# One 512-column matmul for the rounded operand and its rest, with the halves added on VectorE

## The chip, the cores and the metric

The kernel runs on one core of one Trainium2 chip. The metric is the device time of one execution in microseconds (us), as the median of several runs. A profile of one further execution records every instruction; its span runs from the first instruction to the last.

## The reference

One layer of a decoder trunk over 256 tokens of width 2048 in float32, then a last norm. Attention has 16 heads of width 128 in three kinds (sliding window, blocks, differential), whose q, k and v come from one product; a mixture of 32 experts picks two for each token; a gated embedding closes the layer.

```python
u = rms_norm(h, g_mix);  proj = u @ w_in             # 5120 columns: q, k, v of all heads
h = h + concat(ya, yb, yc) @ w_out                   # three kinds of attention, 2048 x 2048
h = h + hier_moe(rms_norm(h, g_ffn), ...)            # top group, then top 2 of its 8 experts
h = h + sigmoid(rms_norm(h, g_ple) @ w_gate) * (p @ w_proj)
return rms_norm(h, g_final)
```

## The kernel before

Everything is held transposed: features on the 128 partitions, the 256 tokens along the free axis. The three dense products (`w_in`, `w_out`, `w_gate`) run in a rounded float32 format, in three terms. A weight block W (128 output columns by all 2048 rows, 1 MB) is split into its rounded value `hi` and the rest `lo`, and the operand U likewise into `uhi` and `ulo` (`yhi`, `ylo` for the attention's output, `ghi`, `glo` for the gate). The product is hi·uhi + hi·ulo + lo·uhi. Each term is 16 matmuls (k = 0 to 15) of a 128 by 128 weight tile with 256 columns of the operand, and all 48 add up in one PSUM bank's columns 0 to 255.

There are 40 blocks of `w_in` (`N_PROJ`; the list `PROJ` says for each whether it is a q, k or v), 16 of `w_out` (to block 55) and 16 of `w_gate`. The order on each engine is written by hand as a loop over steps j, one block to a step, and semaphores tie the engines together:

- SyncE (SP) loads the blocks, and later the experts' weights, into a ring of 16 slots. A slot is refilled when TensorE has used it.
- ScalarE (ACT) makes `hi` of block j+3 in step j (`split_hi`, line 646).
- VectorE (DVE) makes `lo` of block j+2 in step j (`split_lo`, line 820).
- TensorE (PE) runs the head's attention pieces that are due in step j, then the block (`project`, lines 1228 to 1230; `out_heads`, lines 1301 to 1303; `gate`, line 1493).

After a block, its 256 columns are copied out of the bank. In `w_in` ACT does that for q and v (`take_block`, line 664) and DVE for k (`take_k`, lines 871 and 874). Two banks alternate, so block n may start only when block n-2 has been taken (`qv_free`). DVE also adds each `w_out` block to the residual stream `h` (`add_out`, line 953), which `route` (line 1311) on PE waits for, and does the softmax of each head (`softmax_in`, `softmax_out`, lines 884 to 915): PE transposes the probabilities of a head (`transpose_probs`, line 1273) one step after its logits.

The gate stage has 16 blocks c. The first three run interleaved, while `ghi` and `glo` are still being made. From c = 3 on each block is 16 matmuls hi·ghi, 16 hi·glo, 16 lo·ghi in this order. Inside block 4, behind the hi·ghi pass, PE spreads the norm's factor over the partitions (`spread_rstd(1)`, line 1245), and DVE copies it to `rbc` (line 852). Only then can DVE work through the blocks in order: scale (line 1149), after c = 2 to 12 the `lo` of block c+3 (line 820), then, behind ACT's sigmoid, two more products and sums (lines 1153, 1154).

Between the `w_out` blocks and the gate lie the routing and eight rounds of four experts, which stream 400 MB of weights from HBM.

## Time and profile before

| | us |
|---|---|
| Median of 3 runs | 1426.28 |
| Lowest and highest | 1425.48, 1427.89 |
| The profiled execution | 1427.74 |
| Its span, first to last instruction | 1425.9 |

The profiled execution's time is 1.84 us above its span, and 1.46 us above the median of the runs. PE is busy 1089.2 us of the span (76%), DVE 483.6 (34%), ACT 287.5 (20%), GpSimd (POOL) 89.1 (6%). A matmul's end is modelled in these records, so the distance from one start to the next says more than its duration.

### The profile page before, as it was taken

The numbers are of one execution on the slowest core, as the hardware profiler recorded it, in microseconds if no ns is written. First come the engines' busy times: TensorE is split into PE (matmuls) and PEld (weight loads), VectorE is DVE, ScalarE is ACT, GpSimd is POOL, SyncE is SP. The second block draws the span as 40 slices with busy tenths as digits, with TensorE's granted clock in tenths as the row PEclk, the third lists the DMA queues.
The fourth block names the chain that finished last, engine by engine and source line by source line (L and its number), as shares of the span: only waits on it lengthen the run. The fifth ranks groups of instructions, "written<-read, shape, count | busy, mean of one in ns | idle before, by whom it ended". The sixth has DMA issues, their size and how long they took to land.

```text
span 1425.9 us, 22686 instructions
## 1 busy us (share of the span) xinstructions
PE 1089.2 (76%) x9906; PEld 778.5 (55%) x9906; DVE 483.6 (34%) x822; ACT 287.5 (20%) x480; POOL 89.1 (6%) x85
## 2 busy tenths in 40 slices
PE   8999999999996775586485566568558657656996
PEld 7999999999953442252252233225225224313996
DVE  7766675444321210131031021113013103112874
ACT  6444454433211000000000000000000000003561
POOL 3100000044300000000000000000000000000111
PEclk9999999999999987797899798879779779979997
DMA  9844544566589999999999999999999999999521
GB/s 353 307 159 156 176 168 156 192 246 250 202 343 432 430 426 428 434 431 428 428 435 430 430 429 429 434 431 434 424 431 434 433 426 429 435 430 420 194 80 59
DMA packets 33683, 491.66 MB, mean 345 GB/s; under 512 B 3883, under 2 KB 6075, under 8 KB 7644
## 3 DMA queue, kind: packets, MB, share of 16 engines
q1 hardware_dynamic: 32860, 488.76, 82.4%
q0 software_dynamic: 768, 2.10, 0.5%
q8 instruction: 43, 0.70, 0.2%
q14 instruction: 12, 0.10, 0.0%
HBM read 488.72 MB, written 5.27 MB: 346 GB/s over the span
## 4 chain that ended last, share of the span: by engine, by line
PE 58%; DMA 35%; DVE 3%; issue 1%; ACT 1%; DVEq 0%; SPq 0%; POOL 0%; POOLq 0%; ACTq 0%
DMA ring_a<-in_w 35%; PE bank L1427 11%; PE bank L1493 6%; PE bank L1228 5%; PE bank L1230 5%; PE bank L1229 5%; PE bank L1465 5%; PE bank L1417 5%; PE bank L1479 4%; PE bank L1301 2%; PE bank L1302 2%; PE bank L1303 2%; DVE work L1101 1%; PE bank L1191 1%; DMA h<-in_xT 1%
## 5 line engine op out<-in xcount | busy, mean ns | idle before, releaser
L1427 PE MATMUL bank<-ring_a,tokT 128*32 128x256 f32 x2048 | 164.8, 492 | 128.6 <-DMA ring_a<-in_w 128.6
L1427 PEld LDWEIGHTS bank<-ring_a,tokT 128*32 128x32 f32 x2048 | 78.3, 140 | 218.0 <-DMA ring_a<-in_w 145.9
L1228 PE MATMUL bank<-uhi,whi 128*128 128x256 f32 x608 | 175.1, 288 | 0.0
L1230 PE MATMUL bank<-uhi,wlo 128*128 128x256 f32 x608 | 172.0, 283 | 0.0
L1229 PE MATMUL bank<-ulo,whi 128*128 128x256 f32 x608 | 171.9, 283 | 0.0
L820 DVE TENSOR_TENSOR wlo<-ring_a,whi 128x2048 fp32r<-128x2048 f32 x71 | 167.9, 2374 | 9.2 <-ACT whi L646 9.0
L1100 DVE TENSOR_SCALAR work<-work 128x128 f32<-128x128 f32 x32 | 7.3, 227 | 467.9 <-ACT work L744 467.9
L646 ACT CAST whi<-ring_a 128x2048 fp32r<-128x2048 f32 x71 | 134.8, 1906 | 71.5 <-DMA ring_a<-in_w_out 39.9
L744 ACT ACTIVATE work<-bank 128x128 f32<-128x128 f32 x32 | 8.9, 278 | 636.5 <-PE bank L1427 636.5
L1229 PEld LDWEIGHTS bank<-ulo,whi 128*128 128x128 f32 x608 | 116.5, 192 | 0.0
L1228 PEld LDWEIGHTS bank<-uhi,whi 128*128 128x128 f32 x608 | 116.5, 192 | 0.0
L1230 PEld LDWEIGHTS bank<-uhi,wlo 128*128 128x128 f32 x608 | 116.4, 191 | 0.0
L1427 PE MATMUL bank<-ring_u,tokT 128*32 128x256 f32 x1024 | 77.6, 462 | 45.7 <-DMA ring_u<-in_w 38.9
L1427 PE MATMUL bank<-ring_y,tokT 128*32 128x256 f32 x1024 | 76.3, 464 | 42.7 <-DMA ring_y<-in_w 42.7
L1109 DVE COPY o<-bank 32x512 f32<-32x512 f32 x64 | 43.7, 682 | 156.3 <-PE bank L1465 155.3
L1427 PEld LDWEIGHTS bank<-ring_y,tokT 128*32 128x32 f32 x1024 | 37.4, 133 | 84.1 <-DMA ring_y<-in_w 51.4
L1427 PEld LDWEIGHTS bank<-ring_u,tokT 128*32 128x32 f32 x1024 | 36.5, 131 | 80.9 <-DMA ring_u<-in_w 42.3
L1301 PE MATMUL bank<-yhi,whi 128*128 128x256 f32 x256 | 73.8, 288 | 0.0
L1417 PE MATMUL bank<-work,hp 128*128 128x128 f32 x512 | 65.7, 285 | 10.2 <-DVE work L1084 9.0
L1303 PE MATMUL bank<-yhi,wlo 128*128 128x256 f32 x256 | 72.4, 283 | 0.0
L1302 PE MATMUL bank<-ylo,whi 128*128 128x256 f32 x256 | 72.4, 283 | 0.0
L1417 PEld LDWEIGHTS bank<-work,hp 128*128 128x128 f32 x512 | 60.9, 197 | 20.5 <-DVE work L1084 11.8
(202 smaller groups left out, 1377.4 us busy)
## 6 DMA issues: line engine op xcount, KB each, us to landing
ring_a<-in_w SPq DMA_DIRECT2D x32, 4096.0 KB, 32.7
ring_u<-in_w SPq DMA_DIRECT2D x16, 4096.0 KB, 24.6
ring_a<-in_w SPq DMA_DIRECT2D x32, 2048.0 KB, 28.1
ring_y<-in_w SPq DMA_DIRECT2D x16, 4096.0 KB, 34.8
ring_a<-in_w_in SPq DMA_DIRECT2D x40, 1024.0 KB, 4.9
ring_u<-in_w SPq DMA_DIRECT2D x16, 2048.0 KB, 31.6
ring_y<-in_w SPq DMA_DIRECT2D x16, 2048.0 KB, 31.8
ring_a<-in_w_out SPq DMA_DIRECT2D x16, 1024.0 KB, 4.8
```

The costliest lines, as they stand in the source:

```text
L646: nc.scalar.copy(hi_of(n)[:, :], staging(n)).then_inc(whi_ready, 1)
L820: V.tensor_tensor(lo_of(n)[:, :], staging(n), hi_of(n)[:, :].bitcast(F32), ALU.subtract)\
L1228: mm(o, hi[:, k, :], uhi[:, k, :], start=k == 0, stop=False)
L1229: mm(o, hi[:, k, :], ulo[:, k, :], start=False, stop=False)
L1230: last = mm(o, lo[:, k, :], uhi[:, k, :], start=False, stop=k == KT - 1)
L1301: mm(o, hi[:, a, :], yhi[:, a, :], start=i == 0, stop=False, skip_group_check=True)
L1302: mm(o, hi[:, a, :], ylo[:, a, :], start=False, stop=False, skip_group_check=True)
L1303: last = mm(o, lo[:, a, :], yhi[:, a, :], start=False, stop=ends and i == upto - 1, skip_group_check=True)
L1417: last = mm(bank[2 + i % 2][:, k * P:(k + 1) * P], hp[:, t, 4 * i + k, :], sel[:, t, :], start=t == 0, stop=t == TT - 1)
L1427: last = mm(bank[x % 2][SLOTS * j:SLOTS * (j + 1), 0:2 * P] .rearrange("p (m f) -> p m f", m=2), tokT[:, 4 * quarter + k, SLOTS * x:SLOTS ...
L1465: last = mm(bank[5 + x % 2][SLOTS * q:SLOTS * (q + 1), :], hidT[:, SLOTS * j:SLOTS * (j + 1)], w[:, q * 512:(q + 1) * 512], start=j == 0, ...
L1493: return mm(bank[GATE_BANK[c % 6]][:, 0:S], blk(of_w(N_HEAD + c))[:, k, :], of_g[:, k, :], start=k == 0 and of_w is hi_of and of_g is ghi, ...
```

## The change

`uhi` and `ulo` become the two halves of one tile `u2` (and `y2`, `g2`), so that one matmul can stream both, 512 columns, past one weight tile. The two products hi·uhi and hi·ulo land in the two halves of the PSUM bank; lo·uhi is added to the first half as before. Whoever takes a block must now add the halves: in `w_in` that is DVE for q, k and v (`take_block` leaves ACT), with a `tensor_reduce` over the pair; `add_out` adds one half and then the other; the gate's scale becomes a `tensor_reduce` and a product.

```diff
-        uhi = place("uhi", [P, KT, S], U_AT, F32R)
-        ulo = place("ulo", [P, KT, S], U_AT + 16 * KB, F32R)
+        u2 = place("u2", [P, 2, KT, S], U_AT, F32R)
+        uhi, ulo, yhi, ylo, ghi, glo = (v[:, i, :, :] for v in (u2, y2, g2) for i in range(2))
...
+        def by_sum(b):
+            return bank[b][:, :].rearrange("p (i t) -> p t i", i=2)
...
-            def take_k(n):
...
-                V.tensor_tensor(qkv["k"][PROJ[n][2]], bank[DENSE_BANK[n % 2]][:, 0:S], rbc[:, :], ALU.mult)\
-                    .then_inc(k_taken, 1)
+            def take_block(n):
+                b, _, buf = PROJ[n]
+                dst = v_raw if b == "v" else qkv[b][buf]
+                block_done(dve, n)
+                last = V.tensor_reduce(dst, by_sum(DENSE_BANK[n % 2]), AX.X, ALU.add)
+                if n == K_BLOCKS[0]:
+                    last.then_inc(k0_copied, 1)
+                elif b == "k":
+                    link(last)
+                    V.tensor_tensor(dst, dst, rbc[:, :], ALU.mult).then_inc(k_taken, 1)
+                else:
+                    last.then_inc(qv_taken, 1)
...
-                V.tensor_tensor(h[:, m, :], bank[OUT_BANK[m % 4]][:, 0:S], h[:, m, :], ALU.add).then_inc(h_ready, 1)
+                with_hi, with_lo = halves(OUT_BANK[m % 4])
+                link(V.tensor_tensor(h[:, m, :], with_lo, h[:, m, :], ALU.add))
+                V.tensor_tensor(h[:, m, :], with_hi, h[:, m, :], ALU.add).then_inc(h_ready, 1)
...
-                for n in K_BLOCKS:
-                    if n + 1 == j:
-                        take_k(n)
+                if 0 < j <= N_PROJ:
+                    take_block(j - 1)
...
-                V.tensor_tensor(sg, bank[GATE_BANK[c % 6]][:, 0:S], rbc[:, :], ALU.mult).then_inc(gate_taken, 1)
+                link(V.tensor_reduce(sg, by_sum(GATE_BANK[c % 6]), AX.X, ALU.add))
+                V.tensor_tensor(sg, sg, rbc[:, :], ALU.mult).then_inc(gate_taken, 1)
...
+            def both_sums(b, w, moving, start, stop):
+                return mm(bank[b][:, :].rearrange("p (i t) -> p i t", i=2), w, moving, start=start, stop=stop,
+                          skip_group_check=True)
...
-                    mm(o, hi[:, k, :], uhi[:, k, :], start=k == 0, stop=False)
-                    mm(o, hi[:, k, :], ulo[:, k, :], start=False, stop=False)
-                    last = mm(o, lo[:, k, :], uhi[:, k, :], start=False, stop=k == KT - 1)
+                    both_sums(b, hi[:, k, :], u2[:, :, k, :], k == 0, k == KT - 1)
+                    last = mm(bank[b][:, 0:S], lo[:, k, :], uhi[:, k, :], start=False, stop=k == KT - 1,
+                              skip_group_check=True)
...
                 for k in range(KT):
-                    gate(c, hi_of, ghi, k)
+                    both_sums(GATE_BANK[c % 6], blk(hi_of(N_HEAD + c))[:, k, :], g2[:, :, k, :], k == 0, k == KT - 1)
                 if c == GROUP3 + 1:
                     spread_rstd(1)
-                for k in range(KT):
-                    gate(c, hi_of, glo, k)
```

`link` puts a wait between an instruction of DVE and the next one that reads its result. Block 0 of `w_in` and the first three gate blocks keep their separate passes, now into the two halves; all other blocks use `both_sums`: 1088 instructions of 512 columns stand for 2176 of 256.

On PE the first block of the projection loop (block 2; `whi_72` and `wlo_54` are its `hi` and `lo`, and after the change `whi_69` and `wlo_54`) began like this before, ahead of which stand the last two passes of block 1:

```order
L1191 MATMUL bank<-ulo,whi_71 128x256 x16
L1191 MATMUL bank<-uhi,wlo_53 128x256 x16
L1228 MATMUL bank<-uhi,whi_72 128x256
L1229 MATMUL bank<-ulo,whi_72 128x256
L1230 MATMUL bank<-uhi,wlo_54 128x256
```

and begins like this now, where `u_60` is the joint tile:

```order
L1203 MATMUL bank<-u_60,whi_68 128x512 x16
L1197 MATMUL bank<-u_60,wlo_52 128x256 x16
L1197 MATMUL bank<-u_60,wlo_53 128x256 x16
L1203 MATMUL bank<-u_60,whi_69 128x512
L1240 MATMUL bank<-u_60,wlo_54 128x256
```

Three instructions for each k became two, and the joint pass of block 1 now stands ahead of block 0's last pass.

On DVE at the head of the program, from the attention's scalars to the `lo` of block 5 (`wlo_57`), there stood:

```order
L860 ISA lam,small<-lam 128x64
L860 ISA small 128x1
L865 TENSOR_SCALAR nsinks<-vec 128x6
L866 TENSOR_SCALAR subg<-vec 128x1
L820 TENSOR_TENSOR wlo_55<-ring_a,whi_73 128x2048
L871 COPY att<-bank 128x256
L820 TENSOR_TENSOR wlo_56<-ring_a,whi_70 128x2048
L820 TENSOR_TENSOR wlo_57<-ring_a,whi_71 128x2048
```

and there stands now:

```order
L859 ISA lam,small<-lam 128x64
L859 ISA small 128x1
L864 TENSOR_SCALAR nsinks<-vec 128x6
L865 TENSOR_SCALAR subg<-vec 128x1
L871 TENSOR_REDUCE att<-bank 128x256
L819 TENSOR_TENSOR wlo_55<-ring_a,whi_70 128x2048
L871 TENSOR_REDUCE att<-bank 128x256
L819 TENSOR_TENSOR wlo_56<-ring_a,whi_67 128x2048
L871 TENSOR_REDUCE att<-bank 128x256
L819 TENSOR_TENSOR wlo_57<-ring_a,whi_68 128x2048
```

Blocks 0 and 2, which ACT took, now wait in DVE's queue behind the scalars and between the splits.

On DVE in the gate stage, from the arrival of the norm's factor (`rbc`) to the `lo` of gate block 5 (`wlo_57`), there stood:

```order
L852 COPY rbc<-bank 128x256
L1149 TENSOR_TENSOR sig_t<-bank,rbc 128x256
L1153 TENSOR_TENSOR sig_t<-sig_t,ple 128x256
L1154 TENSOR_TENSOR h<-sig_t,h 128x256
L1149 TENSOR_TENSOR sig_t<-bank,rbc 128x256
L1153 TENSOR_TENSOR sig_t<-sig_t,ple 128x256
L1154 TENSOR_TENSOR h<-sig_t,h 128x256
L1149 TENSOR_TENSOR sig_t<-bank,rbc 128x256
L820 TENSOR_TENSOR wlo_57<-ring_a,whi_75 128x2048
```

and there stands now:

```order
L851 COPY rbc<-bank 128x256
L1153 TENSOR_REDUCE sig_t<-bank 128x256
L1154 TENSOR_TENSOR sig_t<-sig_t,rbc 128x256
L1158 TENSOR_TENSOR sig_t<-sig_t,ple 128x256
L1159 TENSOR_TENSOR h<-sig_t,h 128x256
L1153 TENSOR_REDUCE sig_t<-bank 128x256
L1154 TENSOR_TENSOR sig_t<-sig_t,rbc 128x256
L1158 TENSOR_TENSOR sig_t<-sig_t,ple 128x256
L1159 TENSOR_TENSOR h<-sig_t,h 128x256
L1153 TENSOR_REDUCE sig_t<-bank 128x256
L1154 TENSOR_TENSOR sig_t<-sig_t,rbc 128x256
L819 TENSOR_TENSOR wlo_57<-ring_a,whi_72 128x2048
```

Three more instructions stand ahead of that `lo`.

## Rows read from the trace of the kernel before

**Rows 1.** The page's chain that ended last, by line.
```profile
DMA ring_a<-in_w 35%; PE bank L1427 11%; PE bank L1493 6%; PE bank L1228 5%; PE bank L1230 5%; PE bank L1229 5%; PE bank L1465 5%; PE bank L1417 5%; PE bank L1479 4%; PE bank L1301 2%; PE bank L1302 2%; PE bank L1303 2%; DVE work L1101 1%; PE bank L1191 1%; DMA h<-in_xT 1%
```

**Rows 2.** Stages: length, busy PE, PEld, DVE, ACT, POOL; PEclk, DMA share, GB/s.
```profile
28.20:280.80 252.60, 252.60 (x2107) 249.10 (x2106) 159.36 (x279) 118.25 (x207) 25.04 (x34) 1.00 0.53 188
280.80:382.00 101.20, 101.05 (x849) 100.84 (x847) 43.40 (x39) 27.84 (x23) 41.58 (x30) 1.00 0.57 221
...
391.00:1316.40 925.40, 610.28 (x5996) 307.57 (x5994) 177.99 (x342) 66.76 (x147) 0.00 (x0) 0.85 1.00 427
1316.40:1409.70 93.30, 93.30 (x778) 93.10 (x776) 69.17 (x87) 48.92 (x67) 14.29 (x14) 1.00 0.32 117
```

**Rows 3.** The same for ten us at the experts' start.
```profile
395.00:405.00 10.00, 10.00 (x103) 7.33 (x96) 1.38 (x2) 0.00 (x0) 0.00 (x0) 0.86 0.46 162
```

**Rows 4.** Timeline of PE inside a `w_out` block: start us, us, engine, line.
```profile
302.86 0.28 PE L1303 MATMUL bank<-yhi,wlo 128*128 128x256 f32 x1
302.98 0.28 PE L1301 MATMUL bank<-yhi,whi 128*128 128x256 f32 x1
```

**Rows 5.** Groups by line, PE: count | busy us, mean ns | idle before.
```profile
L1228 PE MATMUL bank<-uhi,whi 128*128 128x256 f32 x608 | 175.1, 288 | 0.0
...
L1493 PE MATMUL bank<-ghi,whi 128*128 128x256 f32 x256 | 33.2, 284 | 0.0
```

**Rows 6.** Timeline of PE in block 0 of `w_in`.
```profile
15.74 3.50 PE L1191 MATMUL bank<-ulo,whi 128*128 128x256 f32 x16
19.17 0.81 PE L1197 MATMUL bank<-choice_t,work 33*6 33x384 f32 x2
```

**Rows 7.** Busy time in that stretch, columns as in rows 2.
```profile
15.70:19.10 3.40, 3.40 (x18) 3.33 (x16) 3.40 (x4) 2.53 (x2) 0.00 (x0) 0.52 1.03 410
```

**Rows 8.** Timeline of the weight loads in an expert round's scatter.
```profile
1309.96 0.62 PEld L1479 LDWEIGHTS bank<-work,o 128*128 128x128 f32 x3
```

**Rows 9.** Groups by line, DVE, by shape.
```profile
L1114 DVE TENSOR_TENSOR h<-bank,h 128x512 f32<-128x512 f32 x64 | 44.3, 692 | 24.0 <-PE bank L1479 24.0
L889 DVE TENSOR_REDUCE small<-att 128x1 f32<-128x256 f32 x22 | 9.0, 409 | 0.0
L1153 DVE TENSOR_TENSOR sig_t<-sig_t,ple 128x256 f32<-128x256 f32 x16 | 7.8, 488 | 2.4 <-ACT sig_t L794 2.4
L953 DVE TENSOR_TENSOR h<-bank,h 128x256 f32<-128x256 f32 x16 | 6.6, 424 | 40.7 <-PE bank L1303 40.7
```

**Rows 10.** Timeline of PE, ACT and DVE around block 2.
```profile
28.33 0.28 PE L1228 MATMUL bank<-uhi,whi 128*128 128x256 f32 x1
...
24.69 0.37 ACT L664 COPY att<-bank 128x256 f32<-128x256 f32 x1
...
24.07 4.54 DVE L860 CUSTOM_DVE_ANT_0 lam<-lam 128x64 f32<-128x64 f32 x1
...
28.61 0.14 DVE L866 TENSOR_SCALAR subg<-vec 128x1 f32<-128x1 f32 x1
```

**Rows 11.** Timeline of DVE and PE around the first head's probabilities.
```profile
49.87 0.35 DVE L884 SCALAR_TENSOR_TENSOR att<-bank,rs,work 128x128 f32<-128x128 f32 x1 [0.84 <-DMA work<-bias_rows]
...
52.96 0.17 DVE L904 RECIPROCAL small<-small 128x2 f32<-128x2 f32 x1
...
53.18 0.55 PE L1273 MATMUL bank<-cst,att 128*128 128x128 f32 x3
```

**Rows 12.** Timeline of PE and DVE around gate blocks 4 and 5.
```profile
1341.94 0.61 PE L1245 MATMUL bank<-diag,cst 128*128 128x128 f32 x4
...
1343.05 0.42 DVE L1149 TENSOR_TENSOR sig_t<-bank,rbc 128x256 f32<-128x256 f32 x1
...
1346.79 2.28 DVE L820 TENSOR_TENSOR wlo<-ring_a,whi 128x2048 fp32r<-128x2048 f32 x1
...
1350.05 2.08 PE L1493 MATMUL bank<-ghi,wlo 128*128 128x256 f32 x16
```

**Rows 13.** Timeline of PE behind the last gate block.
```profile
1412.53 0.59 PE L1238 MATMUL bank<-cst,acc 128*128 128x1 f32 x2 [2.80 <-ACT out_sq L788]
```

More of the change, by code:

```diff
@@ L220, in layer @@
         wlo = [place(f"wlo{i}", [P, SLOT], A_AT + 8 * KB * i, F32R) for i in range(8)]
-        uhi = place("uhi", [P, KT, S], U_AT, F32R)
-        ulo = place("ulo", [P, KT, S], U_AT + 16 * KB, F32R)
-        yhi = place("yhi", [P, HEADS, S], Y_AT, F32R)
-        ylo = place("ylo", [P, HEADS, S], Y_AT + 16 * KB, F32R)
-        ghi = place("ghi", [P, KT, S], Y_AT, F32R)
-        glo = place("glo", [P, KT, S], Y_AT + 16 * KB, F32R)
+        u2 = place("u2", [P, 2, KT, S], U_AT, F32R)
+        y2 = place("y2", [P, 2, HEADS, S], Y_AT, F32R)
+        g2 = place("g2", [P, 2, KT, S], Y_AT, F32R)
+        uhi, ulo, yhi, ylo, ghi, glo = (v[:, i, :, :] for v in (u2, y2, g2) for i in range(2))
         x_sq = place("x_sq", [P, KT, S], Y_AT)
@@ L460, in fill_landed, with halves @@
             eng.wait_ge(slot_loaded[pos], it * (16 * len(LOADS_AT[pos])) + 16 * (head + LOADS_AT[pos].index(fill) + 1))
+        def halves(b):
+            return bank[b][:, 0:S], bank[b][:, S:2 * S]
+        def by_sum(b):
+            return bank[b][:, :].rearrange("p (i t) -> p t i", i=2)
         def block_done(eng, n):
@@ L658, in _ @@
             nc.scalar.activation(x_sq[:, :, :], h[:, :, :], ACT.Square).then_inc(x_squared, 1)
-            def take_block(n):
-                b, _, buf = PROJ[n]
-                if b == "k":
-                    return
-                block_done(act, n)
-                nc.scalar.copy(v_raw if b == "v" else qkv[b][buf], bank[DENSE_BANK[n % 2]][:, 0:S]).then_inc(qv_taken, 1)
             def take_v(i):
@@ L1189, in project_pass @@
                 w = blk(of_w(n))
+                o = halves(DENSE_BANK[n % 2])[of_u is ulo]
                 for k in range(k0, k1):
-                    last = mm(bank[DENSE_BANK[n % 2]][:, 0:S], w[:, k, :], of_u[:, k, :],
-                              start=k == 0 and of_w is hi_of and of_u is uhi, stop=k == KT - 1 and of_w is lo_of)
-                return last
+                    last = mm(o, w[:, k, :], of_u[:, k, :], start=k == 0 and of_w is hi_of and of_u is uhi,
+                              stop=k == KT - 1 and (of_w is lo_of or of_u is ulo), skip_group_check=True)
+                return last
+            def both_sums(b, w, moving, start, stop):
+                return mm(bank[b][:, :].rearrange("p (i t) -> p i t", i=2), w, moving, start=start, stop=stop,
+                          skip_group_check=True)
             def bias_tables():
@@ L1212, in first_projections @@
                 pe.wait_ge(whi_ready, 1)
-                project_pass(1, hi_of, uhi)
+                for k in range(KT):
+                    both_sums(DENSE_BANK[1], blk(hi_of(1))[:, k, :], u2[:, :, k, :], k == 0, k == KT - 1)
                 pe.wait_ge(wlo0_ready, 1)
                 project_pass(0, lo_of, uhi).then_inc(dense_ready, 1)
-                project_pass(1, hi_of, ulo)
                 pe.wait_ge(wlo_ready, 1)
@@ L1223, in project @@
                 pe.wait_ge(wlo_ready, n)
-                o = bank[DENSE_BANK[n % 2]][:, 0:S]
+                b = DENSE_BANK[n % 2]
                 for k in range(KT):
@@ L1297, in out_heads @@
                 hi, lo = blk(hi_of(n)), blk(lo_of(n))
-                o = bank[OUT_BANK[m % 4]][:, 0:S]
+                b = OUT_BANK[m % 4]
                 for i in range(first, upto):
                     a = ORDER[i]
-                    mm(o, hi[:, a, :], yhi[:, a, :], start=i == 0, stop=False, skip_group_check=True)
-                    mm(o, hi[:, a, :], ylo[:, a, :], start=False, stop=False, skip_group_check=True)
-                    last = mm(o, lo[:, a, :], yhi[:, a, :], start=False, stop=ends and i == upto - 1,
-                              skip_group_check=True)
+                    stop = ends and i == upto - 1
+                    both_sums(b, hi[:, a, :], y2[:, :, a, :], i == 0, stop)
+                    last = mm(bank[b][:, 0:S], lo[:, a, :], yhi[:, a, :], start=False, stop=stop, skip_group_check=True)
                 if ends:
@@ L1491, in gate @@
             def gate(c, of_w, of_g, k):
-                return mm(bank[GATE_BANK[c % 6]][:, 0:S], blk(of_w(N_HEAD + c))[:, k, :], of_g[:, k, :],
+                return mm(halves(GATE_BANK[c % 6])[of_g is glo], blk(of_w(N_HEAD + c))[:, k, :], of_g[:, k, :],
                           start=k == 0 and of_w is hi_of and of_g is ghi,
-                          stop=k == KT - 1 and (of_w is lo_of if c >= GROUP3 - 1 or c == 1 else of_g is glo),
+                          stop=k == KT - 1 and (of_w is lo_of or of_g is glo),
                           skip_group_check=True)
```

6 lines of the change are left out of this document (removed).

## The prediction

> **What bounds the kernel now.** I read the chain that ended last first, then the busy time by stage, then the timelines where the two disagree or where the change moves work. In the chain the expert weights' DMA is the largest piece, and the dense lines of PE (1228 to 1230, 1301 to 1303, 1493) come next [rows 1]. By stage [rows 2]: from 28 to 382 us (`w_in` and `w_out`) and from 1316 to 1410 us (gate) PE is busy without a break at a granted clock of 1.00, the 2.4 GHz level, with DMA at 0.53, 0.57 and 0.32. From 391 to 1316 us DMA is at 1.00 and 427 GB/s: that stage is bound by HBM. So a faster dense head helps only if the experts' stream starts earlier with it. It does: just before the stream settles, DMA runs at 0.46 [rows 3], because the ring is full and waits for PE's first expert matmuls. The whole expert stage hangs on the head's end and should move with it.
>
> **What a joint matmul saves.** Two dense matmuls start 0.12 us apart [rows 4], and 48 of them make a block (5.76 us). 256 columns at 2.4 GHz would be 0.107 us, so something other than columns sets 0.120. At the lower level, 1.2 GHz, the same instruction shows what: 16 of them take 15.74 to 19.17 us, 0.214 us each, at a granted clock of 0.52 [rows 6, 7]. 256 columns at 1.2 GHz are 0.213. Nothing is added there, so the 0.013 us is not a fixed addition; it looks like a second path, most likely the weight load, that needs 0.120 us and hides behind 0.213 us of columns. Then 512 columns at 2.4 GHz, 0.213 us, hide it too. The nearest row is the experts' scatter, where each record passes 256 float32 columns with a 128 by 128 weight load of its own: three loads start (0.62 - 0.19) / 2 = 0.215 us apart [rows 8], that is 512 columns at one per cycle. I take 0.216 us for a joint matmul. The bounds are 0.213 (columns alone) and 0.240 (twice what 256 take).
>
> The pair costs 0.240 now, so each joint matmul saves 0.024 us. The counts: 608 pairs in blocks 2 to 39 [rows 5] and 16 in block 1; 16 x 16 = 256 in `w_out`; in the gate 13 of the 16 blocks behind the 256 of [rows 5], so 208. Together 1088 x 0.024 = **-26.1 us**. The lo matmul behind a joint one I leave at 0.120, since the next weight load still has to fit into its 256 columns; its floor is 0.107, and 1088 of them would give up to 14 us more.
>
> **What taking a block costs DVE.** No row shows a reduce over pairs. The nearest are a reduce of 256 elements, 0.41 us, and an addition over 512 elements that reads PSUM, 0.69 us [rows 9]. Both follow about 1 ns for each element plus 0.16 us, so I take 0.69. The lower bound is the 0.42 of a plain read of 256 [rows 9]; the upper is 1.4, should an element that lies 256 places from its neighbour in the bank cost two. A wait between linked instructions adds 0.04. q and v thus cost DVE 0.65 us of its queue, 28 times; k costs 0.7 more than before. DVE was busy 159 of 253 us in `w_in` [rows 2], so 26 us more leave it under 190 of some 238: on the mean covered by PE. ACT loses 28 copies of 0.37 us, which nobody waited for. Two places are not covered.
>
> *Block 2.* PE starts it at 28.33; ACT had taken block 0 at 24.69 [rows 10]. Now DVE takes it, but DVE is inside a scalar product from 24.07 to 28.61 and leaves the scalars at 28.75 [rows 10]. Its reduce ends at 29.5, while PE with block 1's joint pass is there at 27.95. **+1.6 us** (+1.2 to 2.3 by the reduce's bounds). Behind DVE wait the lo of blocks 3 to 5, which are not due yet.
>
> *First probabilities.* They were ready at 53.13 and PE took them at 53.18, so nothing was spare [rows 11]. DVE had 0.84 us of idle time ahead of that softmax [rows 11]; taking blocks 3 and 4 adds 0.65 + 0.7, so the softmax starts 0.5 later. PE arrives at 53.1 + 1.6 - 5 x 0.384 = 52.8 and waits until 53.65. **+0.9 us.** In later steps the probabilities lie ready ahead of PE; each block shrinks by 0.384 us, and I count nothing.
>
> *Route.* `add_out` becomes two additions of 0.42 with a link. For 15 of 16 blocks it is behind the next block's matmuls; the last stands before the routing: **+0.5 us.**
>
> **The gate stage.** This is where the gain is eaten. Gate block 5 needs its lo matmuls' weights, made by DVE behind c = 0 to 2, and that queue starts with the spread factor. Before, that split ran 1346.79 to 1349.07, and PE came for it at 1350.05: 1.0 us to spare [rows 12]. Three things move:
> - The spread stands behind block 4's hi pass. That pass grows from 16 x 0.120 to 16 x 0.216, block 3 shrinks by 0.38: the spread at 1341.94 [rows 12] comes 1.15 us later.
> - DVE's scale of 0.33 us of queue becomes a reduce and a product, 1.06: three times +0.73 = +2.2.
> - PE is there earlier: two blocks of 0.38, and block 5's first part is 3.46 instead of 3.84, -1.15.
>
> So the weights are ready at 1352.4 and PE wants them at 1348.9: **+3.5 us**. From block 6 on DVE needs some 4.3 us a block against PE's 5.4, and the lead returns. In the stall PE idles; after 2.8 us of idle time at the end the next matmuls ran slow [rows 13]. If PE falls to the 1.2 GHz level here, block 5's 16 lo matmuls take 0.213 instead of 0.120 each: **+1.5 us**, which I count (0 if it does not fall, 3 if it lasts on into block 6). Behind the last block the reduce and its link stand on the path to the end: **+0.7 us.**
>
> The new product reads two SBUF operands, as line 1153 does, whose mean is 0.49 against 0.42 for a single undisturbed one [rows 9, 12]; that is within the rounding of the 0.73.
>
> Sum: -26.1 + 1.6 + 0.9 + 0.5 + 3.5 + 1.5 + 0.7 = -17.4 us. The profiled execution took 1427.74 us, so it would take 1410.3; the median of the runs lies 1.46 lower, so 1409 us.
>
> **Two rules against it.** The Trainium skill, page "TensorE: Matmul & The Clock Gate", section "Back-to-back issue gap", puts the warm gap at N/2.4 plus 2.5 ns: 109 ns at 256 columns and 216 at 512. The trace agrees at 512 (0.215) and differs at 256, where it shows 0.120; by the page alone a pair would save 2.6 ns, an estimate of 3 us in all, and the sum would end above today's time. The Trainium skill, page "PSUM — Partial Sum Buffer", its table of specifications, states cache lines of 8 bytes and that non-contiguous patterns slow matmuls; were a strided read by VectorE slowed as well, the reduce would go to its upper bound, and no row here shows one.
>
> **The rivals.**
> 1. *The reduce costs 1.4 us.* Against it: the reduces of rows 9 follow their elements. For it: all of those read neighbours. Then +0.7 each time: 0.7 at block 2, about 1 at the first probabilities, 2.1 in the gate's stall, 0.7 at the end, 0.5 where other probabilities become tight: 5 us, so 1414. Chance 0.17.
> 2. *Half of the saving stays out:* the 0.013 us is a fixed part, and a joint matmul takes 0.227. Against it: 0.214 at the lower level [rows 6]. Gross -14.5; the stalls stay near 1.6, 0.5, 3.4 + 1.5 and 0.7: -6.5, so 1420. Chance 0.11.
> 3. *A joint matmul takes as long as two* (0.238 to 0.240): PE's time goes by columns at the rate seen at 256, and joining them changes nothing but one fixed share. For it: 0.120 is what every dense row shows. Against: 0.215 [rows 8]. The gross saving is 0 to 3 us, the stalls remain (1.2, 0, 0.5, 3.1 + 1.5, 0.7, together 7): slower, 1431 to 1434. The point that decides is 0.233 us for one joint matmul, where 1088 x 0.007 is what the stalls cost. Chance 0.07.
> 4. *More:* the lo matmuls fall to 0.11 as well, or the clock holds and the gate's stall is shorter: 1397 to 1405. Chance 0.11.
>
> **How the numbers follow.** My forecast, 1405 to 1412, has 0.50. Rival 1 has 0.17, rival 2 0.11, rival 4 0.11, rival 3 0.07; 0.04 is left for what I do not see, half of it near today's time. The range 1400 to 1421 holds the forecast, rivals 1 and 2 and a half of 4. A measurement of this kernel tells about 0.2%, 2.9 us, from no change. Below 1423.4: 0.91. Within: 0.02. Above 1429.1: 0.07.
>
> **What the profile after would show.** Joint matmuls 0.216 us apart, and `w_in` blocks of 5.38 us where 5.76 stood. PE idle some 1.6 us at block 2, waiting for a DVE reduce; some 0.9 at the first probabilities; some 3.5 behind gate block 5's joint pass, waiting for line 819. The expert stage as long as before, its start 18 us earlier. Reduces of 0.69 us. The forecast is wrong if joint matmuls stand over 0.22 us apart, if the reduces last over 1 us, or if DMA is saturated at the experts' start, so that the stage does not follow the head.

## The result and the profile after

| | us |
|---|---|
| Before, 12 runs beside it: median (lowest to highest) | 1426.82 (1424.11 to 1428.90) |
| After, 12 runs: median (lowest to highest) | 1424.57 (1422.57 to 1425.42) |
| Ratio of after to before, 95% interval | 0.9984 [0.9977, 0.9992] |
| Profiled execution after, and its span | 1424.96, 1423.2 |

The change is worth -2.3 us where -17.4 were forecast, and the time lies above the whole range of 1400 to 1421 us.

By stage the same picture: length, busy PE, PEld, DVE, ACT, POOL; PEclk, DMA share, GB/s. These rows of the changed kernel answer to [rows 2, 3]:

```profile
28.20:276.50 248.30, 247.19 (x1499) 215.82 (x1498) 180.67 (x318) 110.27 (x181) 25.10 (x34) 1.00 0.54 191
276.50:375.00 98.50, 98.31 (x591) 86.60 (x589) 48.92 (x56) 27.57 (x22) 41.48 (x29) 1.00 0.58 227
385.00:1310.30 925.30, 612.95 (x5997) 307.70 (x5997) 178.38 (x343) 66.69 (x147) 0.00 (x0) 0.85 1.00 427
1310.30:1406.20 95.90, 92.70 (x570) 83.69 (x569) 78.02 (x102) 48.92 (x67) 14.59 (x14) 0.98 0.29 109
395.00:405.00 10.00, 9.27 (x117) 6.07 (x113) 4.63 (x18) 1.13 (x3) 0.00 (x0) 1.00 0.79 315
```

The chain that ended last, in shares of the span by line, answers to [rows 1]; the joint matmul is line 1203 there:

```profile
DMA ring_a<-in_w 32%; PE bank L1203 17%; PE bank L1437 10%; PE bank L1240 5%; PE bank L1475 5%; PE bank L1427 4%; PE bank L1489 4%; DMA ring_y<-in_w 4%; PE bank L1503 3%; PE bank L1314 2%; DVE work L1105 1%; DMA h<-in_xT 1%; PE bank L1278 0%; DVE wlo L819 0%; PE bank L1321 0%
```

`w_in` is 4.3 us shorter, `w_out` 2.7, the expert stage as long as before (925.3 us against 925.4), and the gate stage is 2.6 us longer (95.9 against 93.3). The head's gain does reach the experts: the ten us from 395 on now carry 315 GB/s where 162 stood. What is missing is the gain itself, and the timeline of PE in a `w_out` block shows why (start us, us, engine, line; [rows 4] of before):

```profile
300.23 0.40 PE L1203 MATMUL bank<-y,whi 128*128 128x512 f32 x1
300.46 0.28 PE L1314 MATMUL bank<-y,wlo 128*128 128x256 f32 x1
300.58 0.40 PE L1203 MATMUL bank<-y,whi 128*128 128x512 f32 x1
```

Line 1203 is the joint matmul, line 1314 the lo matmul of `w_out`. From joint to lo 0.23 us pass, from there to the next joint 0.12, together 0.35. Over all 608 pairs of `w_in` the medians are 0.233 us from a joint start to the lo start and 0.117 from there on: 0.350 for what took 3 x 0.120 = 0.360. The forecast had 0.336. Where joint matmuls stand in a row, as in the gate, they start 0.227 apart. The page's group of those of `w_in` (count | busy us, mean ns | idle before, and what ended it; [rows 5]) shows one wait in front of them, of 1.1 us:

```profile
L1203 PE MATMUL bank<-u,whi 128*128 128x512 f32 x624 | 221.9, 401 | 1.1 <-DVE att L871 1.1
```

Now DVE's side. Its groups, which answer to [rows 9]: the reduces over pairs, and the two additions of `add_out`:

```profile
L871 DVE TENSOR_REDUCE att<-bank 128x256 f32<-128x512 f32 x40 | 27.5, 688 | 44.5 <-PE bank L1240 44.5
L1153 DVE TENSOR_REDUCE sig_t<-bank 128x256 f32<-128x512 f32 x16 | 11.0, 688 | 10.6 <-PE bank L1503 10.6
L958 DVE TENSOR_TENSOR h<-bank,h 128x256 f32<-128x256 f32 x16 | 6.8, 425 | 0.5
L957 DVE TENSOR_TENSOR h<-bank,h 128x256 f32<-128x256 f32 x16 | 6.8, 422 | 34.3 <-PE bank L1314 34.3
```

The reduce takes 0.688 us, as forecast: with partners 256 places apart its 512 elements take what the 0.692 us of [rows 9] are for 512 neighbouring ones.

Four places of the timeline follow. Block 2 ([rows 10]): the scalar products hold DVE until 28.7, the reduce comes at 28.88, PE starts at 29.62.

```profile
29.62 0.50 PE L1203 MATMUL bank<-u,whi 128*128 128x512 f32 x1 [1.11 <-DVE att L871]
...
24.17 4.53 DVE L859 CUSTOM_DVE_ANT_0 lam<-lam 128x64 f32<-128x64 f32 x1
...
28.88 0.69 DVE L871 TENSOR_REDUCE att<-bank 128x256 f32<-128x512 f32 x1
```

The first probabilities ([rows 11]): ready at 53.10, taken at 53.95. PE does not wait for them, as it starts the matmul ahead of them at 53.83.

```profile
45.64 0.43 DVE L972 TENSOR_TENSOR att<-att,rbc 128x256 f32<-128x256 f32 x1
...
49.84 0.34 DVE L887 SCALAR_TENSOR_TENSOR att<-bank,rs,work 128x128 f32<-128x128 f32 x1
...
52.93 0.17 DVE L907 RECIPROCAL small<-small 128x2 f32<-128x2 f32 x1
...
53.95 0.49 PE L1284 MATMUL bank<-cst,att 128*128 128x128 f32 x3
```

In the kernel before, the product that is line 972 here ran beside GpSimd's product of 45.03 us and took 1.99 us:

```profile
44.50 1.99 DVE L967 TENSOR_TENSOR att<-att,rbc 128x256 f32<-128x256 f32 x1
...
45.03 1.17 POOL L594 TENSOR_TENSOR router<-router,vec 128x576 f32<-128x576 f32 x1
```

After the change GpSimd's product comes earlier and ends at 45.44:

```profile
44.27 1.17 POOL L601 TENSOR_TENSOR router<-router,vec 128x576 f32<-128x576 f32 x1
```

DVE's product starts behind it, at 45.64, and takes 0.43 us. The 1.56 us less, with the 0.84 us that DVE idled there before, pay for the new reduces ahead of the softmax.

The gate ([rows 12]): PE reaches block 5's lo matmuls behind a joint pass that began at 1339.87, and waits for line 819.

```profile
1339.87 3.82 PE L1203 MATMUL bank<-g,whi 128*128 128x512 f32 x16
1346.88 3.59 PE L1503 MATMUL bank<-g,wlo 128*128 128x256 f32 x16 [3.20 <-DVE wlo L819]
...
1344.55 2.28 DVE L819 TENSOR_TENSOR wlo<-ring_a,whi 128x2048 fp32r<-128x2048 f32 x1
```

The busy time of the stretch behind that wait (columns as in the table of stages, [rows 7]):

```profile
1346.90:1351.00 4.10, 4.10 (x19) 4.02 (x20) 4.03 (x5) 1.75 (x2) 0.52 (x1) 0.58 0.00 0
```

After 3.2 us of idle PE the granted clock is 0.58 on the mean of these 4.1 us, mostly the 1.2 GHz level. The 16 lo matmuls take 3.59 us; those of the last block, at 1.00, take 2.07. Routing and tail ([rows 13]):

```profile
375.42 0.64 PE L1321 MATMUL bank<-router,h 128*128 128x36 f32 x4 [0.61 <-DVE h L958]
...
1404.16 2.07 PE L1503 MATMUL bank<-g,wlo 128*128 128x256 f32 x16
1409.76 0.58 PE L1249 MATMUL bank<-cst,acc 128*128 128x1 f32 x2 [3.53 <-ACT out_sq L787]
```

The idle time ahead of the last sums was 2.80 and is 3.53: +0.7. In the routing PE waits 0.61 us for the second addition. Behind that come 24 transposes (line 1392 here), and they ran at the 1.2 GHz level in this execution:

```profile
377.80:381.10 3.30, 3.30 (x17) 3.30 (x16) 2.85 (x14) 2.19 (x4) 0.72 (x1) 0.50 1.00 424
```

From the first of them to the next matmul of another line 4.32 us pass, where the kernel before took 3.69 at a granted clock of 1.00.

### The profile page after: what moved, and what is told of

It is laid out like the page before. It is cut to its first block, busy times and chain, and to the rows that moved or that the text cites. A ratio compares the mean times of both kernels' runs of the same rounds, so it can differ in the third digit from the quotient of the medians.

```text
span 1423.2 us, 20553 instructions
## 1 busy us (share of the span) xinstructions
PE 1084.3 (76%) x8818; PEld 722.7 (51%) x8818; DVE 520.5 (37%) x893; ACT 278.5 (20%) x452; POOL 89.6 (6%) x85
## 4 chain that ended last, share of the span: by engine, by line
PE 56%; DMA 36%; DVE 5%; issue 2%; ACT 1%; DVEq 0%; SPq 0%; POOLq 0%; POOL 0%; ACTq 0%
DMA ring_a<-in_w 32%; PE bank L1203 17%; PE bank L1437 10%; PE bank L1240 5%; PE bank L1475 5%; PE bank L1427 4%; PE bank L1489 4%; DMA ring_y<-in_w 4%; PE bank L1503 3%; PE bank L1314 2%; DVE work L1105 1%; DMA h<-in_xT 1%; PE bank L1278 0%; DVE wlo L819 0%; PE bank L1321 0%
## 5 line engine op out<-in xcount | busy, mean ns | idle before, releaser
L1203 PE MATMUL bank<-u,whi 128*128 128x512 f32 x624 | 221.9, 401 | 1.1 <-DVE att L871 1.1
L1240 PE MATMUL bank<-u,wlo 128*128 128x256 f32 x608 | 169.9, 279 | 0.0
L1203 PEld LDWEIGHTS bank<-u,whi 128*128 128x128 f32 x624 | 117.1, 188 | 28.1 <-DVE att L871 1.3
L1240 PEld LDWEIGHTS bank<-u,wlo 128*128 128x128 f32 x608 | 114.8, 189 | 0.0
L1203 PE MATMUL bank<-y,whi 128*128 128x512 f32 x256 | 91.4, 400 | 0.0
L1475 PE MATMUL bank<-ring_a,diag 128*32 128x512 f32 x512 | 71.4, 708 | 3.4 <-ACT diag L747 3.4
L1314 PE MATMUL bank<-y,wlo 128*128 128x256 f32 x256 | 71.3, 278 | 0.0
L1427 PEld LDWEIGHTS bank<-work,hp 128*128 128x128 f32 x512 | 60.4, 195 | 20.1 <-DVE work L1088 12.2
L1489 PE MATMUL bank<-work,o 128*128 128x256 f32 x256 | 61.8, 392 | 10.7 <-DVE o L1113 10.7
L750 ACT COPY o<-bank 32x512 f32<-32x512 f32 x64 | 37.0, 578 | 152.6 <-PE bank L1475 151.8
```

The lines of the kernel that those rows point to most:

```text
L750: nc.scalar.copy(o4[SLOTS * x:SLOTS * (x + 1), 512 * q:512 * (q + 1)], bank[5 + x % 2][SLOTS * q:SLOTS * (q + 1), :]).then_inc(o4_act, 1)
L1203: return mm(bank[b][:, :].rearrange("p (i t) -> p i t", i=2), w, moving, start=start, stop=stop, skip_group_check=True)
L1240: last = mm(bank[b][:, 0:S], lo[:, k, :], uhi[:, k, :], start=False, stop=k == KT - 1, skip_group_check=True)
L1314: last = mm(bank[b][:, 0:S], lo[:, a, :], yhi[:, a, :], start=False, stop=stop, skip_group_check=True)
L1427: last = mm(bank[2 + i % 2][:, k * P:(k + 1) * P], hp[:, t, 4 * i + k, :], sel[:, t, :], start=t == 0, stop=t == TT - 1)
L1475: last = mm(bank[5 + x % 2][SLOTS * q:SLOTS * (q + 1), :], hidT[:, SLOTS * j:SLOTS * (j + 1)], w[:, q * 512:(q + 1) * 512], start=j == 0, ...
```

## Experiments on the price of a joint matmul

Two things were open: why a joint matmul takes 0.227 and not 0.216, and whether the additions on DVE account for the rest. Each median below is to be read beside that of the kernel before, measured with it: 1426.04 us for `e1_adjacent` to `e4_narrow`, 1426.76 for `e5_runs` to `e8_apart`, 1426.61 for the last two.

**`e1_adjacent`: the operand's halves side by side.**

```diff
-        u2 = place("u2", [P, 2, KT, S], U_AT, F32R)
+        u2 = place("u2", [P, KT, 2, S], U_AT, F32R)
...
-                    both_sums(b, hi[:, k, :], u2[:, :, k, :], k == 0, k == KT - 1)
+                    both_sums(b, hi[:, k, :], u2[:, k, :, :], k == 0, k == KT - 1)
```

`y2` and `g2` likewise.

> The changed kernel with the two halves side by side for each k, so that a joint matmul streams 512 neighbouring columns instead of two pieces of 256 that lie 16 KB apart. Theory A (each rounded matmul carries a fixed 0.013 us beside its columns at the 2.4 GHz level): nothing changes, joint matmuls 0.227 to 0.233 us apart from the next, time within 1.5 us of the changed kernel, some 2 us under the kernel before. Theory B (the two pieces cost it, 512 neighbours take 0.216): 1088 x 0.011 to 0.017, 12 to 18 us faster than the changed kernel.

Measured: 1423.49 us (1422.00 to 1424.61), ratio 0.9980 [0.9971, 0.9989]; the spacings stay at 0.227, 0.233 and 0.117. That the 512 columns come from two places costs nothing.

**`e4_narrow`: the kernel before, each lo matmul of `w_out` as two of 128 columns.**

```diff
-                    last = mm(o, lo[:, a, :], yhi[:, a, :], start=False, stop=ends and i == upto - 1,
-                              skip_group_check=True)
+                    for t in range(TT):
+                        last = mm(o[:, t * P:(t + 1) * P], lo[:, a, :], yhi[:, a, t * P:(t + 1) * P], start=False,
+                                  stop=ends and i == upto - 1, skip_group_check=True)
```

> The kernel before, but each lo matmul of the 16 blocks of w_out is two of 128 columns instead of one of 256: what does a rounded matmul of fewer columns take? Theory A (columns at 2.4 GHz plus a fixed 0.013 us): 0.067 us each, 0.133 a pair where 0.120 stood, blocks of 6.4 us where 6.2 stood, the kernel 3 to 4 us slower. Theory C (a floor of 0.120 us from the weight load, whatever the columns): 0.120 each, 0.240 a pair, blocks of 8.1 us, the kernel some 30 us slower.

Measured: 1452.68 us (one run), `w_out` blocks of 7.86 us where 6.20 stood. PE's timeline in a block:

```profile
303.13 0.28 PE L1302 MATMUL bank<-ylo,whi 128*128 128x256 f32 x1
303.25 0.34 PE L1304 MATMUL bank<-yhi,wlo 128*128 128x128 f32 x2
303.42 0.33 PE L1301 MATMUL bank<-yhi,whi 128*128 128x256 f32 x1
303.59 0.28 PE L1302 MATMUL bank<-ylo,whi 128*128 128x256 f32 x1
```

One round, from line 1302 to line 1302, takes 0.46 us where 0.36 stood; part of the delay shows only at the matmul behind the pair. Splitting costs (7.86 - 6.20) / 16 = 0.104 us for each pair of halves, so two of 128 columns take 0.224 and one 0.112. A fixed share alone would add 0.013, a time in proportion nothing. Both theories miss it (6.4 and 8.1 us a block). Below 256 columns something sets a floor, under the 0.120 of 256.

**`e6_three`: a joint matmul of `w_out` as 384 and 128 columns**, with the halves side by side.

```diff
-                    both_sums(b, hi[:, a, :], y2[:, :, a, :], i == 0, stop)
+                    for c0, c1 in ((0, 384), (384, 512)):
+                        mm(bank[b][:, c0:c1], hi[:, a, :], y2[:, a, :, :].rearrange("p i t -> p (i t)")[:, c0:c1],
+                           start=i == 0 and c0 == 0, stop=stop, skip_group_check=True)
```

> The changed kernel with the halves side by side, and in w_out each joint matmul as one of 384 columns and one of 128. Theory 'a fixed 0.013 us for each instruction beside its columns at 2.4 GHz, and a floor of 0.112 us': 0.173 us from the start of the 384 to the next, 0.112 for the 128, 0.120 for the lo: 0.405 for a product against 0.350, w_out blocks 0.9 us longer (6.9), about 1438 us. Rival 'a joint matmul is slow because of its 512 columns, in proportion to them': 0.180 at most for 384 if the rate of 256 (0.120) holds, 0.170 if that of 512 (0.227) does. The 384 columns tell a straight line (0.173) from the latter two by 0.003 to 0.007 us only; a value above 0.185 or under 0.165 refutes all three.

Measured: 1439.16 us (one run) and `w_out` blocks of 6.95 us, 0.95 more than the 6.00 of the changed kernel, or 0.059 for each k: 0.350 + 0.059 = 0.409. It fits the straight line (0.405) and the rivals (0.402 to 0.412) alike, so it decides nothing.

**`e9_widths`: the price by itself.** Rows of matmuls whose sums nobody reads:

```diff
+            def row(n, columns, upto, one=False):
+                moving = uhi[:, 0:2, :].rearrange("p k t -> p (k t)")[:, 0:columns]
+                for k in range(upto):
+                    mm(bank[7][:, 0:columns], blk(hi_of(n))[:, 0 if one else k, :], moving, start=True, stop=True,
+                       skip_group_check=True)
...
                     project_pass(0, hi_of, uhi, 4 * i, 4 * i + 4)
+                    if i == 0:
+                        row(0, 512, 4)
...
                 pe.wait_ge(wlo_ready, 1)
+                for columns in (512, 384, 256, 192, 128, 64):
+                    row(1, columns, KT)
+                row(1, 256, KT, one=True)
                 project_pass(1, lo_of, uhi).then_inc(dense_ready, 1)
```

> The changed kernel with added matmuls whose sums nobody reads, all with rounded operands: 4 of 512 columns behind the first piece of block 0, where the granted clock was near 0.5, and ahead of block 1's lo pass, at 1.00, rows of 16 with 512, 384, 256, 192, 128 and 64 columns, each with other weights, and 16 of 256 that all have the same weights. Theory 'columns at 2.4 GHz plus a fixed 0.013 us, never under 0.112': 0.227, 0.173, 0.120, 0.112, 0.112, 0.112 us from start to start, and 0.120 for the same weights. Rival 'the time goes up in steps or in proportion': 0.18 or 0.17 for 384. Rival 'the 0.013 belongs to a change of weights': 0.107 for the row with the same weights. At the lower clock: 0.427 if the fixed part is not seen there, 0.440 or more if it is.

Measured in one run, from pieces of PE's timeline, one row for each size (start, time from the first start to the last end, and how many). The first row begins with the second of the four of 512 columns at the start, and the next is the pass behind those four; then come 512, 384, 256, 192, 128 and 64 columns, and 256 with the same weights:

```profile
11.48 1.05 PE L1216 MATMUL bank<-u,whi 128*128 128x512 f32 x2
...
12.76 4.66 PE L1197 MATMUL bank<-u,whi 128*128 128x256 f32 x28
...
26.93 1.30 PE L1216 MATMUL bank<-u,whi 128*128 128x512 f32 x5
...
29.99 1.03 PE L1216 MATMUL bank<-u,whi 128*128 128x384 f32 x5
...
31.93 1.00 PE L1216 MATMUL bank<-u,whi 128*128 128x256 f32 x7
...
33.87 0.83 PE L1216 MATMUL bank<-u,whi 128*128 128x192 f32 x6
...
35.51 0.94 PE L1216 MATMUL bank<-u,whi 128*128 128x128 f32 x7
...
37.04 1.17 PE L1216 MATMUL bank<-u,whi 128*128 128x64 f32 x9
...
39.08 1.12 PE L1216 MATMUL bank<-u,whi 128*128 128x256 f32 x8
```

The granted clock of the first piece stands in this row (columns as in the table of stages):

```profile
11.40:12.70 1.30, 1.30 (x4) 0.99 (x4) 1.30 (x4) 1.29 (x4) 0.00 (x0) 0.50 1.00 425
```

A piece lasts (count - 1) spacings and one record. The records' lengths (shortest, median, longest, ns):

```profile
L1216 PE MATMUL bank<-u,whi x3: 389/389/389, 26.9 to 27.4; 128*128 128x512 f32 x3
...
L1216 PE MATMUL bank<-u,whi x3: 334/334/334, 30.0 to 30.3; 128*128 128x384 f32 x3
...
L1216 PE MATMUL bank<-u,whi x4: 283/283/283, 32.0 to 32.4; 128*128 128x256 f32 x4
```

So (1.30 - 0.389) / 4 = 0.228 for 512 columns, (1.03 - 0.334) / 4 = 0.174 for 384, (1.00 - 0.283) / 6 = 0.120 for 256; to the nanosecond the starts lie 0.227, 0.173 and 0.120 apart once a row has settled. Columns at 2.4 GHz are 0.213, 0.160 and 0.107: the same 0.013 us on top each time. At 192, 128 and 64 columns the spacing stays at 0.111 to 0.112, a floor. With the same weights 256 columns still take 0.120. And at a granted clock of 0.50, from 11.48 to 12.76, three take 1.28 us, 0.427 each, which is 512 columns at 1.2 GHz with nothing on top.

The theory holds in every point, and both rivals fall: a fixed 0.013 us, seen at 2.4 GHz and not at 1.2, whether the weights change or not. PE loaded them for each matmul all the same, also in the row with the same weights:

```profile
38.02 1.98 PEld L1216 LDWEIGHTS bank<-u,whi 128*128 128x128 f32 x16
```

So this row rules out that new weights cost the 0.013 us; it does not rule out the load itself.

**`e8_apart`: the changed kernel with each joint matmul taken apart again**; the layout, DVE's additions and the order stay.

```diff
-                return mm(bank[b][:, :].rearrange("p (i t) -> p i t", i=2), w, moving, start=start, stop=stop,
-                          skip_group_check=True)
+                for i, half in enumerate(halves(b)):
+                    last = mm(half, w, moving[:, i, :], start=start and i == 0, stop=stop, skip_group_check=True)
+                return last
```

> The changed kernel with each joint matmul as two of 256 columns with the same weights, into the two halves of the bank; DVE's additions, the order and the waits stay. It tells the saving of the joint matmuls from the price of the additions. Theory 'a joint matmul saves 0.010 to 0.013 us, and the additions cost the rest': this kernel is 8 to 12 us slower than the changed one, 1433 to 1437 us, above the kernel before by the stalls alone (block 2, routing, gate, tail: 6 to 9 us, the gate's stall a little shorter since PE comes later). Rival 'joint matmuls save nothing, and the additions cost nothing': 1424 to 1427 us, like both.

Measured: 1434.96 us (1434.15 to 1435.97), ratio to before 1.0062 [1.0048, 1.0076]. This splits the change in two: the additions on DVE cost 1434.96 - 1426.76 = 8.2 us, and the joint matmuls give back 1434.96 - 1424.57 = 10.4 us (the latter between two sets of runs, whose kernels before agree within 0.1 us). Both are differences to the same median, so they add up to the measured change by themselves. PE's waits at block 2 and gate block 5 stand here too, somewhat shorter:

```profile
29.40 0.51 PE L1204 MATMUL bank<-u,whi 128*128 128x256 f32 x2 [0.56 <-DVE att L871]
...
1354.59 3.65 PE L1504 MATMUL bank<-g,wlo 128*128 128x256 f32 x16 [3.02 <-DVE wlo L819]
```

In this profile the four places cost 0.7 (block 2), 0.5 (routing), 4.7 (gate) and 0.7 us (tail), 6.6 together; in that of the changed kernel 8.0 (below). The wait at block 2 is the least steady: 0.56 here, 1.11 after the change, 1.80 in `e1_adjacent` and 2.16 in `e2_gate_lo`, with the same order of DVE's instructions at the head.

## Experiments on the waits, and a faster kernel

**`e2_gate_lo`: lo of gate block 5 is split ahead of the spread factor.**

```diff
             diagonal(2)
+            split_lo(N_HEAD + 5)
             link(take_spread(1))
...
-                if GATE_LO <= c + 1 < KT - GATE_LO + 1:
+                if GATE_LO < c + 1 < KT - GATE_LO + 1:
```

> The changed kernel, but VectorE makes the lo of gate block 5 ahead of the copy of the spread factor instead of behind the third scale. If the stall of 3.6 us behind gate block 5's joint pass and the lower clock after it come from that order alone: the stall and the clock's fall are gone, gate blocks 5 and 6 take 5.6 us each, 4.5 to 5.5 us faster than the changed kernel, some 7 us (0.5%) under the kernel before. Rival: something else is as late (the bank of an earlier block, the hi of a later one), and the stall moves to block 6 or 7: under 2 us.

Measured: 1419.71 us (1416.66 to 1421.69), ratio 0.9959 [0.9945, 0.9973]. Block 5's lo matmuls follow their joint pass (1342.20), and the granted clock from 1346 to 1351 us is 1.00; a wait of 0.56 us is left one block later:

```profile
1342.20 2.08 PE L1504 MATMUL bank<-g,wlo 128*128 128x256 f32 x16
...
1348.48 2.17 PE L1504 MATMUL bank<-g,wlo 128*128 128x256 f32 x16 [0.56 <-DVE wlo L819]
```

By the medians that is 4.9 us under the changed kernel, 4.1 if each is taken against the kernel before that was measured with it (6.3 and 2.3 us under). The blocks show the same: from last matmul to last matmul gate blocks 5 and 6 of the changed kernel take 10.31 and 5.80 us where an undisturbed one takes 5.57, together 4.97 more; here block 6, with the wait that is left, takes 6.38, 0.81 more. So the stall and the clock behind it were worth 4.97 us, and the move gave back 4.2.

**`e3_scalars`: block 0 is taken ahead of the scalar products.** They become a function that is called behind it:

```diff
                 if 0 < j <= N_PROJ:
                     take_block(j - 1)
+                if j == 1:
+                    scalars()
```

> The changed kernel, but VectorE takes block 0 ahead of the attention's scalars (the product that lasts 4.5 us) instead of behind them. If PE's 1.4 us of idle time at block 2 is that queue alone: block 2 starts behind block 1 without a gap, and the head ends 1.0 to 1.5 us earlier; 1 to 1.5 us faster than the changed kernel. Rival: the start is given back at the first probabilities, which hang on the bias transfer and not on PE: 0 to 0.5 us.

Measured: 1423.48 us (1421.84 to 1424.92), ratio 0.9982 [0.9973, 0.9991]. Block 2 starts without a wait, and block 3 has one, since lo of block 3 and the taking of block 1 now queue behind the scalars:

```profile
35.08 0.50 PE L1206 MATMUL bank<-u,whi 128*128 128x512 f32 x1 [0.74 <-DVE att L872]
```

The last matmul of block 6 starts 0.25 us earlier than after the change (59.57 against 59.82), and the time cannot be told from that of the changed kernel. The rival's price is right (0 to 0.5 us), its place is not: of the 1.2 us won at block 2, 0.9 are lost at block 3 and not at the first probabilities.

**`e5_runs`: in `w_in` 16 joint matmuls in a row, then 16 lo matmuls.**

```diff
                     both_sums(b, hi[:, k, :], u2[:, :, k, :], k == 0, k == KT - 1)
+                for k in range(KT):
                     last = mm(bank[b][:, 0:S], lo[:, k, :], uhi[:, k, :], start=False, stop=k == KT - 1,
```

> The changed kernel, with each w_in block's 16 joint matmuls first and its 16 lo matmuls behind them, instead of in turn. Theory 'instructions in turn cost 0.003 us more': a row of joint matmuls showed 0.227 us apart and a row of lo matmuls 0.120, in turn 0.233 and 0.117, so 16 x (0.350 - 0.347) = 0.05 us for a block, 38 blocks, 1.9 us less than the changed kernel: 1422.6 us, w_in blocks of 5.55 us. Rival 'DVE or the weights' arrival sets the pace of w_in': the blocks keep 5.60 us or waits appear, and the time stays at 1424.6 us within 0.5.

Measured: 1422.25 us (1421.01 to 1424.87), ratio 0.9971 [0.9961, 0.9981]: 2.3 us under the changed kernel by the medians. Block 3 takes 5.57 us (5.66 in the changed kernel), joint starts lie 0.227 apart, lo starts 0.120:

```profile
29.61 3.92 PE L1203 MATMUL bank<-u,whi 128*128 128x512 f32 x16 [1.51 <-DVE att L871]
33.37 2.08 PE L1241 MATMUL bank<-u,wlo 128*128 128x256 f32 x16
```

The intervals of the two kernels overlap. From the last matmul of block 2 to that of block 39 239.92 us pass, 240.88 in the changed kernel: by the trace the edit is worth 1.0 us, half of the theory's 1.9.

**`e7_best`: four moves together.** Lo of gate block 5 as above and that of block 6 behind c = 2; the scalars behind step 3's split; rows instead of turns in `w_in` and `w_out`.

```diff
+                if c == 2:
+                    split_lo(N_HEAD + 6)
-                if GATE_LO <= c + 1 < KT - GATE_LO + 1:
+                if GATE_LO < c < KT - GATE_LO:
...
                     split_lo(j + 2)
+                if j == 3:
+                    scalars()
```

> The changed kernel with four moves: lo of gate block 5 split ahead of the spread factor and that of block 6 behind c = 2; the scalar products behind the lo of block 5 (w_in), with ScalarE's wait for them moved along; joint matmuls in a row and lo matmuls in a row in w_in and in w_out. Theory 'the stalls and the turns are additive': -4.9 from the first gate move as measured, -0.9 from block 6, -1.9 from w_in's rows, -0.8 from w_out's, -0.4 to -1.4 from block 2: 1424.6 - 8.9 to 9.9, 1415 us (1414 to 1417). Rival 'a stall taken away comes back at the next wait', as the scalars alone did: 1417 to 1420 us.

Measured: 1417.32 us (1413.63 to 1417.87), ratio 0.9937 [0.9924, 0.9951], just above the theory's 1414 to 1417, at the lower end of the rival's 1417 to 1420. The waits of blocks 2 and 3 are gone. In the gate one wait came back: behind the earlier split DVE takes block 3 later, and ACT makes hi of block 7 only behind that block's sigmoid. In `w_out` rows gave nothing: 6.03 us a block, 6.00 in turn.

```profile
1345.03 2.31 PE L1209 MATMUL bank<-g,whi 128*128 128x512 f32 x9 [0.46 <-ACT whi L653]
```

**`e10_hi`: as `e7_best`, with `w_out` in turn and hi of gate block 7 made ahead of the sigmoids.**

```diff
-            for n in range(HI_RING, HI_RING + GATE_LO):
+            for n in range(HI_RING, HI_RING + GATE_LO + 1):
...
-                if GATE_LO <= c < KT - HI_RING:
+                if GATE_LO < c < KT - HI_RING:
```

> The kernel of the four moves (1417.3 us), with w_out in turn again (its blocks of 6.03 us in rows against 6.00 in turn: -0.5 us) and with hi of gate block 7 split one block earlier by ScalarE, whose cast PE waited 0.7 us for. Theory 'the last wait of the gate is that cast': no gap of PE over 0.3 us in gate blocks 3 to 15, gate from its first to its last block 75.5 us (76.25 there), 1416 us (1414.5 to 1417.5). Rival 'the next wait is as long': the gate keeps 76.2 us, and the time stays at 1417 within 0.7.

Measured: 1414.42 us (1414.31 to 1416.81), ratio 0.9924 [0.9910, 0.9937], faster than both kernels, before and after the change, and at the lower end of the theory (1414.5 to 1417.5). Its interval overlaps that of `e7_best`, so of the gain over that kernel only the gate's part is shown. There blocks 5 to 15 end 5.57 us apart, without a wait of PE:

```profile
1345.55 3.82 PE L1209 MATMUL bank<-g,whi 128*128 128x512 f32 x16
1349.21 2.08 PE L1510 MATMUL bank<-g,wlo 128*128 128x256 f32 x16
```

Its 12.2 us under the kernel before agree with the prices: 832 pairs in rows at 0.013 and 256 in turn at 0.010 are 13.4, less 0.5 for the second addition in the routing and 0.7 for the tail is 12.2. So close an agreement is luck, as the runs of this kernel lie up to 2.5 us apart.

## Why the prediction was wrong

**The step that failed** is the one on which the largest term stood: "Nothing is added there, so the 0.013 us is not a fixed addition", and from it "I take 0.216 us for a joint matmul". The row at 1.2 GHz was read rightly, and `e9_widths` shows the same at 512 columns (0.427). What failed is the conclusion. A part that is not seen at 1.2 GHz can still be a fixed part at 2.4 GHz, and here it is: 0.013 us at 256, 384 and 512 columns, so that a joint matmul takes 0.227 us and saves 0.010 to 0.013, not 0.024. The second path of 0.120 us that 512 columns would hide is in no row; there is a floor, but it lies at 0.112, under the 0.120 of 256 columns. The nearest row, [rows 8], did not help, as its operands are plain float32 and the dense ones rounded. Its records pass 256 columns in 0.215 us; that these count as 512 was assumed, so the trace did not yet agree with any value at 512.

The Trainium skill, page "TensorE: Matmul & The Clock Gate", section "Wait — 56ns, not 53.3ns?", has such a rule: start to start is exactly the columns at 1.2 GHz while the array is cold, and the columns at 2.4 GHz plus a small fixed cost, seen only at that clock, once it is warm. In form the trace agrees (0.427 us for 512 columns at the low level; the same addition for three sizes at the high one). In size it differs: the page says about 2.5 ns, the rows of rounded operands show 13, and the measurement decides. The prediction weighed only the sum that the page's size gives, not the shape of the rule, which contradicted the step.

Term by term, forecast and then what the runs showed:

| step | forecast | measured |
|---|---|---|
| joint matmuls | -26.1 | -10.4 (`e8_apart` against after) |
| block 2 | +1.6 | +1.3 |
| first probabilities | +0.9 | 0 |
| routing | +0.5 | +1.1 |
| gate stall | +3.5 | +3.4 |
| lower clock behind it | +1.5 | +1.5 |
| tail | +0.7 | +0.7 |
| sum | -17.4 | -2.4 (the medians: -2.3) |

- *Joint matmuls.* At 0.227 in a row they save 0.013 each; in turn with lo matmuls the pair saves only 0.010 (0.360 - 0.350). By stages: 608 x 0.010 + 16 x 0.013 in `w_in`, 256 x 0.010 in `w_out`, 208 x 0.013 in the gate, 11.6 us together, near the 10.4 by medians. Rival 2 named this mechanism with the right 0.227; its 1420 us still missed, because it had no price for the turns: -14.5 gross where -10.4 were measured. Its waits, 7.7 us as it lists them, are near the 8.0 here (with them its sum is -6.8, not the -6.5 it gives).
- *The additions.* `e8_apart` prices them at 8.2 us, the forecast's terms add to 8.7. The reduce's 0.69 us was right, so rival 1 falls.
- *Block 2* held: its first start lies 1.39 us behind the lo matmul ahead of it, 1.27 more than a spacing. How near it came is luck, since the wait was between 0.56 and 2.16 us in other profiles with that order. The two scalar products that hold DVE there take 0.20 and 4.53 us; in `e10_hi`, where they come as GpSimd's sums end, 0.75 and 0.22.
- *First probabilities* missed: the forecast left out that the product of 1.99 us could miss its neighbour on GpSimd. PE does not wait there in the profiles of `e1_adjacent`, `e2_gate_lo`, `e5_runs` and `e8_apart` either.
- *Routing* was twice the forecast by the stages' ends: PE's first expert matmul came 6.85 - 1.08 = 5.77 us earlier than before, `w_out`'s end 6.85. The second addition costs 0.46 of it, as forecast: from the last lo matmul of `w_out` to the first expert matmul 9.10 us pass before, 9.56 in `e1_adjacent`, `e2_gate_lo` and `e10_hi`, which have the same additions, and 10.19 after. The other 0.63 are the transposes at the 1.2 GHz level in this execution; why the clock fell in it and not in those stays open.
- *Gate.* From a joint pass's start to its lo matmuls 3.66 us pass in `e10_hi`, 7.01 after the change: 3.35 of stall. The clock cost 3.59 - 2.07 = 1.52. `e2_gate_lo` gives back 4.2 of the two and keeps 0.8 as a wait one block later.
- *The chain from head to experts* held: the expert stage kept its 925.3 us and moved with the head.

The measured terms add to -2.4 (-10.4 + 8.0). With the 11.6 from the spacings they would add to -3.6, so they are known to about 1 us. What the 0.013 us is made of stays open: the runs exclude the two-piece operand (`e1_adjacent`) and a change of weights (`e9_widths`), but not the weight load, which every matmul of these rows has. An instruction that adds both halves into the same columns, which would spare DVE all additions, was not tried.
